# A hybrid decoder layer on 8 cores: scores of a head pair in its even slot, sums in its odd slot, key and value chunks of the own tile in turn

## The chip, the cores and the metric

The kernel runs on the 8 cores of one Trainium2 chip (two dies of four cores), every core with the same program and its own slice of the data. The cores don't talk to each other. A core has TensorE (PE, matmuls; its weight loads are shown as PEld), VectorE (DVE), ScalarE (ACT), GpSimd (POOL) and SyncE (SP), which issues the DMAs here. Each engine works through its own instructions in their order; semaphores hold an instruction back until another engine has got far enough. The time of a run is device microseconds (us) of the slowest core.

## What is computed

One layer of a decoder step: a prompt of 2048 tokens and, per core, one decoding sequence of 4 new tokens over a paged cache of 2048.

```python
q, k, v, u, vm = split_projection(rmsnorm(hp, norm_mix_g[i]), w_in[i])
o_sb = sb_prompt(q, k, v, sb_bias[i])              # stick-breaking attention, 8 heads of 64
o_mlp = chunk_mlp_prompt(u, vm, w_spatial[i], b_spatial[i])
hp = hp + mix_merge(o_sb, o_mlp, gn_sb[i], gn_mlp[i], w_out[i])
y, conv_p = conv_ffn(rmsnorm(hp, norm_ffn_g[i]), zero_prefix, w_up[i], conv_w[i], conv_b[i], w_down[i])
hp = per_layer_embedding(hp + y, p_prompt[i], norm_ple_g[i], w_ple_gate[i], w_ple_proj[i])

# stick_breaking: z = q k / 8 + bias;  mask = k_pos < q_pos
log_1mb = jnp.where(mask, jax.nn.log_sigmoid(-z), 0.0)
suffix = lax.cumsum(log_1mb, axis=3, reverse=True) - log_1mb
a = jnp.where(mask, jnp.exp(jax.nn.log_sigmoid(z) + suffix), 0.0)
o = jnp.einsum('bhqk,bkhd->bqhd', a, v)
```

The decoding rows go through the same steps, with the cached pages ahead of their own keys.

## The kernel before

A core owns 256 tokens of the prompt. Every matmul of a projection is made three times over operands that are split into a high and a low part (`split`, lines 703 to 706): ACT makes the high part (`high_in`, line 1280), DVE the low part (`low_in`, line 1595), and PE waits for the low one.

**The head of the program.** SP issues the loads of the core's own tokens (`x_own`, four chunks) and of the weights, 512 KB a chunk: key chunks K0 to K3, then value chunks V0 to V3, then the query chunks Q0 to Q3. K0 comes as two halves. PE makes all four key chunks (8 steps of 12 matmuls with 262 columns), then all four value chunks (8 steps of 6 matmuls with 512 columns). Ahead of the last value chunk it turns the root of the mean squares into a row (`root_row(0)`, lines 731 to 737). Then come the decoding rows of the values (`decode_rows`, lines 745 to 748) and the query chunks. DVE copies the row out (`root_row_out`, line 1611), scales the keys with it (`keys_out`, line 1622, four instructions) and only then makes the low parts of the query chunks (line 1595, `s_lo`).

**The attention.** 8 tiles of 256 keys by 8 heads are 64 units; PE goes through them in slots n = 0 to 66. Tile j = n // 8, head = n % 8; two heads are a pair. A slot of PE holds, in this order: the scores of unit n (`scores`, 4 matmuls, lines 860 and 861), a piece of the next tile's key and value projection (`project`, 24 matmuls, in the last tile `mlp_half`, 12), the transposes of unit n - 2 (`turns`, line 907), what two tables put into the slot (`BANK2`, `BANK7`: the halo rows with `halo_sums` line 947 and `halo_scores` line 933 in even slots, `halo_turns` line 939 in odd ones, and the decoding steps `few_...`), and in an even slot from n = 4 on the sums of a pair (`sums`, line 923, both heads of pair (n - 4) / 2).

Behind the scores of a unit ACT makes two sigmoids (`rest` line 1391, `beta` line 1394), DVE a running product (`scan`, line 1724), POOL a multiplication (`weigh`, line 620), PE the transposes, ACT or DVE a copy of them (`turn_out`, lines 1400 and 1730), PE the sums. DVE's own order for n is: in an odd n the addition of a pair's sums (`add_sums((n - 5) // 2)`, lines 1737 and 1740); then `keys_out` (line 1629, heads 1 to 4) or in the last tile `add_half` (line 1812); `add_halo` (line 1765); `scan(n)`; `turn_out(n - 2)` for odd n; then the low parts of keys, tokens and weights. The projection in the slots of heads 2 and 4 takes a PSUM bank that `keys_out` of head 1 and of head 3 sets free (`wait_bank_5_6`). In the last tile `mlp_half(mt)` waits in the same way for `add_half(mt - 2)`.

**The feed-forward part.** PE makes the blocks of the up-projection two by two (gate side, up side). Between block 3 and block 4 stands one matmul that spreads the mean of squares (`mean_of_squares`, line 1149); ACT takes its root, DVE inverts it, and everything that reads the gate banks waits for that.

Of the kernel before, what the change touches and what calls it, by code (L numbers as in the profile page):

```python
# [35 lines left out]
K0, V0, Q0, U0, VM0, OUT0 = 0, 4, 8, 12, 16, 20  # L36
# [21 lines left out]
UNITS = HEADS * TILES  # L58
# [10 lines left out]
def build_program():  # L69
# [185 lines left out]
    def sems(names):  # L255
# [39 lines left out]


    BANK7 = {"rs0": -3, "u3": -2, "rs1": -1, "mix0": 0, "mix2": 2, "om_cols": 6, "om_row": 10,
             "few_z0": 18, "few_z1": 27, "few_total": 30, "few_back": 32, "few_turn": 35, "few_turn_new": 37,
             "few_sum0": 38, "few_sum1": 47, "few_merge": 51, "halo_merge": 60}
    BANK2 = {}  # L300
    for t in range(1, TILES):
# [28 lines left out]

    def slot_of(n):
        return STREAM[n - Q0]

    def own_loads(n):
        return sum(slot_of(m) == slot_of(n) for m in range(Q0, n + 1))
# [92 lines left out]
    with ctx, nc.Block() as block:  # L428

        @block.sync  # L430
        def _(sp):
            def load_w(n):
                if n < Q0:
                    sp.dma_start(land_of(n)[:, :], weights[n]).then_inc(w_landed[n], 16)
                elif n < OUT0:
                    earlier = [m for m in range(Q0, n) if slot_of(m) == slot_of(n)]
                    if earlier:
                        sp.wait_ge(*q_or_u_used(earlier[-1]))
                    sp.dma_start(land_of(n)[:, :], weights[n]).then_inc(s_landed[slot_of(n)], 16)
                else:  # L440
                    if n >= OUT0 + RING and n != APART and n not in EARLY:
                        sp.wait_ge(*used(n - RING))
                    sp.dma_start(land_of(n)[:, :], weights[n]).then_inc(b_landed(n)[0], 16)

            def load_rows(g):

                if g >= 4:
                    sp.wait_ge(x_squared, 2 if g == 4 else 1 if g == 5 else g)
                rows = EXTRA_ROWS if g == EXTRA else P
                sp.dma_start(x_row[g][0:rows, :], x_rows[g, 0:rows, :]).then_inc(x_row_loaded[g % 4], 16)  # L450
# [2 lines left out]
            sp.dma_start(cols[:, :], columns).then_inc(cols_loaded, 16)  # L453
            sp.dma_start(w_land[0][:, 0:BANK], weights[0, :, 0:BANK]).then_inc(k0_landed, 16)
            sp.dma_start(w_land[0][:, BANK:CHUNK], weights[0, :, BANK:CHUNK]).then_inc(w_landed[0], 16)
            for c in range(1, 4):
                sp.dma_start(x_land[0][:, 2 * c:2 * c + 2, :], x_own[:, 2 * c:2 * c + 2, :]).then_inc(x_own_landed[c], 16)
                load_w(K0 + c)
            load_w(V0)
            load_rows(0)  # L460
            load_w(V0 + 1)
            sp.dma_start(ident[:, :], ident_in).then_inc(ident_loaded, 16)
            load_rows(1)
            load_rows(EXTRA)
            load_w(V0 + 2)
            sp.dma_start(consts[:, :], consts_in).then_inc(consts_loaded, 16)
            load_w(V0 + 3)
            for c in range(4):
                load_w(Q0 + c)
            sp.dma_start(far[:, :], far_in).then_inc(tables_loaded, 16)  # L470
# [231 lines left out]
        def _(pe):  # L702
# [5 lines left out]
            def block_of(n, k):  # L708
                hi, lo = split_of(n)
                return hi[:, k * P:(k + 1) * P], lo[:, k * P:(k + 1) * P]  # L710
# [4 lines left out]
                return hi[:, k * BANK + a:k * BANK + b], lo[:, k * BANK + a:k * BANK + b]  # L715

            def wait_w(n, kk):
                pe.wait_ge(w_lo_done, 2 * n + kk + 1)

            def x_of(t, k, a, b):  # L720
                return x_hi[t % 2][:, k, a:b], x_lo[t % 2][:, k, a:b]
# [1 line left out]
            def root_row(t):  # L723

                name = f"rs{t}"
                out, off = (bank[7], 0 if t else OWN0) if t < 2 else (bank[2], 0)
                pe.wait_ge(*before(name))
                pe.wait_ge(rs_made, root_made(t))
                first = 1 + 2 * t if t else 0
                for g in range(2):  # L730
                    last = nc.tensor.transpose(out[:, off + g * P:off + (g + 1) * P], rs_cols[:, first + g:first + g + 1].to_broadcast([P, P]), ident[:, :])
                if t == 0:
                    rows = DEC + HALO + STATE
                    stat = rs_cols[0:rows, EXTRA:EXTRA + 1].to_broadcast([rows, P])
                    nc.tensor.matmul(bank[7][:, 0:HALO], stat, ident[0:rows, DEC:DEC + HALO], start=True, stop=True)
                    nc.tensor.matmul(bank[7][:, DEC0 - STATE:DEC0], stat, ident[0:rows, DEC + HALO:rows], start=True, stop=True)
                    last = nc.tensor.matmul(bank[7][:, DEC0:N], stat, ident[0:rows, 0:DEC], start=True, stop=True)
                last.then_inc(ready(name)[0], 1)
# [17 lines left out]
            for c in range(4):  # L756
                for kk in range(2):
# [3 lines left out]
                    for mt in range(4):  # L761
                        last = split(bank[mt][:, OWN0:N], *rows_of(K0 + c, kk, mt * P, mt * P + P), *x_of(0, k, OWN0, N), k == 0, k == KD - 1)
                        if k == KD - 1:
                            last.then_inc(k_ready, 1)

            for c in range(4):
                if c == 3:
                    pe.wait_ge(ident_loaded, 16)
                    root_row(0)
                for kk in range(2):  # L770
                    k = 2 * c + kk
                    wait_w(V0 + c, kk)
                    for tt in range(2):
                        last = split(bank[5 + tt], *x_of(0, k, OWN0 + tt * P, OWN0 + (tt + 1) * P), *rows_of(V0 + c, kk), k == 0, k == KD - 1)
                        if k == KD - 1:
                            last.then_inc(v_ready, 1)
            pe.wait_ge(x_dec_made, 3)
            for k in range(KD):
                last = decode_rows(bank[4], V0 + k // 2, k)
            last.then_inc(v_dec_ready, 1)  # L780

# [309 lines left out]
            pe.wait_ge(ident_loaded, 16)  # L1091
            for n in range(UNITS + 3):
                j, head = n // HEADS, n % HEADS
                if n < UNITS:
                    scores(n)
                if n < UNITS - HEADS:
                    project(j + 1, head, 0)
                elif n < UNITS:
                    mlp_half(head)
                if n < UNITS - HEADS:  # L1100
                    project(j + 1, head, 1)
                if 2 <= n < UNITS:
                    turns(n - 2)
                if n < 4:
                    mix_chunk(n)
                in_bank2(n)
                in_bank7(n)
                if n == UNITS:
                    turns(n - 2)
                    sb_half(4, (0,))  # L1110
                    sb_half(0, (0,))
                    sb_half(1, (0,))
                if n == UNITS + 1:
                    turns(n - 2)
                    sb_half(2, (0, 1))
                    for mt in (4, 0, 1):
                        sb_half(mt, (1,))
                    sb_half(3, (0, 1))
                if n >= 4 and n % 2 == 0:
                    sums((n - 4) // 2)  # L1120

            for mt in range(5):
# [41 lines left out]
            for j in range(1, JF):  # L1164
                for side in range(1 if j == 1 else 0, 2):
                    n = UP0 + 2 * j + side
                    out = bank[MAIN[j % 4]] if side == 0 else bank[UP[j % 3]]
                    pe.wait_ge(b_lo_done, n - OUT0 + 1)
                    if side == 0:
                        pe.wait_ge(*((out_scaled, block_in(MAIN[j]) + 1) if j < 3 else (h_root, 1) if j == 3 else (gate_out, 2 * (j - 4) + 2)))  # L1170
                    else:
                        pe.wait_ge(*((out_scaled, block_in(UP[j]) + 1) if j < 3 else (f_done, j - 2)))

                    a = 0 if side == 0 else HALO
                    for k in range(KD):
                        last = split(out[:, a:N], *block_of(n, k), hn_hi[:, k, a:N], hn_lo[:, k, a:N], k == 0, k == KD - 1)
                    last.then_inc(gate_ready if side == 0 else up_ready, 1)
                    if j == 1:
                        mean_of_squares()

            pe.wait_ge(p_lo_done, 1)
            pe.wait_ge(h_root, 1)
# [84 lines left out]
        def _(act):  # L1267
# [60 lines left out]
            for c in range(4):  # L1328
                act.wait_ge(x_own_landed[c], 16)
                nc.scalar.activation(x_hi[0][:, 2 * c:2 * c + 2, :], x_land[0][:, 2 * c:2 * c + 2, :], ACT.Copy).then_inc(x_hi_done, 1)  # L1330
                high_in(K0 + c)
            high_in(V0)
            square_rows(0)
            high_in(V0 + 1)
            square_rows(1)
            high_in(V0 + 2)
            square_rows(EXTRA)
            high_in(V0 + 3)
            high_in(Q0)
            high_in(Q0 + 1)  # L1340
            values_out(0, 0)
# [248 lines left out]
        def _(dve):  # L1590
            def low_in(n):
                for kk in range(2):
                    dve.wait_ge(w_hi_done, 2 * n + kk + 1)
                    g, piece = G_MIX + 2 * (n % 4) + kk, slice(kk * BANK, (kk + 1) * BANK)
                    nc.vector.scalar_tensor_tensor(split_of(n)[1][:, piece], land_of(n)[:, piece], cols[:, g:g + 1], f32(split_of(n)[0][:, piece]),  # L1595
                                                   ALU.mult, ALU.subtract).then_inc(w_lo_done, 1)
# [46 lines left out]
            for c in range(4):  # L1643
# [1 line left out]
                ks = slice(2 * c, 2 * c + 2)  # L1645
                nc.vector.tensor_tensor(x_lo[0][:, ks, :], x_land[0][:, ks, :], f32(x_hi[0][:, ks, :]), ALU.subtract).then_inc(x_lo_done, 1)
                low_in(K0 + c)
            for c in range(4):
                low_in(V0 + c)

            nc.vector.tensor_copy(x_dec[:, :, 0:DEC], f32(x_hi[0][:, :, DEC0:N])).then_inc(x_dec_made, 1)
# [481 lines left out]
```

## Time and profile before

| what | value |
|---|---|
| three runs | 638.32, 639.60, 639.93 us (median 639.6) |
| the profiled execution, its own time | 638.26 us |
| its span, slowest core (5) | 636.7 us; all cores 633.1 to 636.7 |
| PE busy | 619.3 us, 97% of the span |
| DVE, ACT, POOL busy | 441.3 us (69%), 364.9 us (57%), 258.4 us (41%) |
| chain that ended last | PE 87%, DVE 4%, issue 4%, DMA 2%, ACT 2% |

The program starts about 1.6 us outside the span (638.26 against 636.7). On core 5 the stages of PE are: keys and values 7.8 to 38.0 us, queries and the mixer's inputs up to 86.8, the 64 attention slots up to about 385, the output projection up to about 398, the feed-forward part and the embedding up to the end.

### The profile page before, as it was taken

Reading aid. Unit: us, or ns where it says so; the run is one execution under the profiler, and the core shown is the slowest. Engines: PE = TensorE matmul, PEld = TensorE weight load, DVE = VectorE, ACT = ScalarE, POOL = GpSimd, SP = SyncE. Lnnn points to the kernel's source line nnn. Section 1 sums busy time; section 2 is a strip of 40 time slices with the busy share of each in tenths; the row PEclk is TensorE's granted clock in tenths of the full one; section 3 lists DMA queues with packets and bytes.
Section 4 is the critical chain, followed back from the end, with each engine's and each line's share of the span. In section 5 each row is a group of like instructions: output and inputs, shape, how many; then the busy total and the mean of one; then the engine's idle time right before and its main releaser. Section 6 shows DMA issues by size and latency. Waiting matters only on the chain.

```text
span 636.7 us, 14786 instructions; the slowest of 8 cores (633.1 to 636.7 us)
## 1 busy us (share of the span) xinstructions
PE 619.3 (97%) x4796; PEld 555.2 (87%) x4796; DVE 441.3 (69%) x708; ACT 364.9 (57%) x597; POOL 258.4 (41%) x422
## 2 busy tenths in 40 slices
PE   6999999999999999999999999999999999999996
PEld 6979788898878878879788888989999999999995
DVE  2669527747858687675857997689978778454564
ACT  4759355557555554646537766666656557443454
POOL 0111014467549568546632573435545443000010
PEclk9899999899999999999999999999999999999998
DMA  8964631052412416015133312565666666666402
GB/s 212 329 217 136 164 118 35 1 170 65 143 58 72 161 51 187 32 44 189 33 137 133 132 55 100 173 197 194 170 193 172 184 183 190 175 187 178 133 1 76
DMA packets 31458, 85.61 MB, mean 134 GB/s; under 512 B 3948, under 2 KB 12140, under 8 KB 31256
## 3 DMA queue, kind: packets, MB, share of 16 engines
q1 hardware_dynamic: 28824, 76.27, 38.7%
q0 software_dynamic: 2560, 8.39, 4.3%
q8 instruction: 42, 0.69, 0.4%
q14 instruction: 32, 0.26, 0.1%
HBM read 82.35 MB, written 2.30 MB: 133 GB/s over the span
## 4 chain that ended last, share of the span: by engine, by line
PE 87%; DVE 4%; issue 4%; DMA 2%; ACT 2%; SPq 0%; DVEq 0%; ACTq 0%
PE bank L704 23%; PE bank L705 22%; PE bank L706 22%; PE bank L923 5%; PE bank L907 4%; PE bank L860 3%; PE bank L861 2%; DMA w_land<-weights 2%; DVE rest L1724 1%; PE bank L947 1%; PE bank L958 1%; PE bank L987 1%; DMA s_land<-weights 1%; PE bank L746 1%; PE bank L933 1%
## 5 line engine op out<-in xcount | busy, mean ns | idle before, releaser
L620 POOL TENSOR_TENSOR beta<-beta,rest 128x512 f32<-128x512 f32 x64 | 77.3, 1208 | 114.5 <-DVE rest L1724 110.1
L704 PE MATMUL bank<-hn_hi,b_hi 128*128 128x262 f32 (+1 forms) x408 | 116.3, 285 | 1.5 <-DVE temp L1935 1.5
L1724 DVE TENSOR_TENSOR_SCAN rest<-rest 128x256 f32<-128x256 f32 x128 | 95.9, 789 | 30.3 <-ACT rest L1391 26.1
L706 PE MATMUL bank<-hn_hi,b_lo 128*128 128x262 f32 (+1 forms) x408 | 115.8, 284 | 0.0
L705 PE MATMUL bank<-hn_lo,b_hi 128*128 128x262 f32 (+1 forms) x408 | 115.5, 283 | 0.0
L1601 DVE TENSOR_TENSOR b_lo<-b_land,b_hi 128x1024 fp32r<-128x1024 f32 x80 | 97.3, 1234 | 14.3 <-ACT b_hi L1287 14.3
L1287 ACT ACTIVATE b_hi<-b_land 128x1024 fp32r<-128x1024 f32 x80 | 80.0, 1047 | 0.0
L704 PEld LDWEIGHTS bank<-hn_hi,b_hi 128*128 128x128 f32 x408 | 76.7, 188 | 2.6 <-issue 2.5
L704 PE MATMUL bank<-x_hi,w_hi 128*128 128x256 f32 (+1 forms) x256 | 73.4, 287 | 4.1 <-DVE w_lo L1595 4.1
L705 PEld LDWEIGHTS bank<-hn_lo,b_hi 128*128 128x128 f32 x408 | 77.0, 189 | 0.1
L706 PEld LDWEIGHTS bank<-hn_hi,b_lo 128*128 128x128 f32 x408 | 76.6, 188 | 0.0
L705 PE MATMUL bank<-x_lo,w_hi 128*128 128x256 f32 (+1 forms) x256 | 72.6, 284 | 0.0
L706 PE MATMUL bank<-x_hi,w_lo 128*128 128x256 f32 (+1 forms) x256 | 72.6, 284 | 0.0
L1391 ACT ACTIVATE rest<-bank,minus_bias 128x512 f32<-128x512 f32 x64 | 44.2, 691 | 41.0 <-PE bank L861 26.0
L704 PEld LDWEIGHTS bank<-x_hi,w_hi 128*128 128x128 f32 x256 | 48.9, 191 | 4.4 <-issue 4.4
L704 PE MATMUL bank<-w_hi,x_hi 128*128 128x512 f32 x128 | 51.2, 400 | 0.0
L685 POOL COPY last_rows<-temp 128x2 f32<-128x2 f32 x22 | 22.1, 1007 | 70.7 <-DVE temp L1919 70.7
L705 PE MATMUL bank<-w_lo,x_hi 128*128 128x512 f32 x128 | 50.7, 396 | 0.0
L706 PE MATMUL bank<-w_hi,x_lo 128*128 128x512 f32 x128 | 50.6, 395 | 0.0
L1400 ACT ACTIVATE aT<-bank 128x512 f32<-128x512 f32 x36 | 21.5, 598 | 49.9 <-PE bank L907 49.9
L705 PE MATMUL bank<-f_lo,b_hi 128*128 128x262 f32 x176 | 50.0, 284 | 0.0
L704 PE MATMUL bank<-f_hi,b_hi 128*128 128x262 f32 x176 | 49.9, 283 | 0.0
(310 smaller groups left out, 1612.6 us busy)
## 6 DMA issues: line engine op xcount, KB each, us to landing
b_land<-weights SPq DMA_DIRECT2D x80, 512.0 KB, 3.9
x_row<-x_rows SPq DMA_DIRECT2D x16, 512.0 KB, 9.5
x_land<-x_tiles SPq DMA_DIRECT2D x7, 1024.0 KB, 7.8
s_land<-weights SPq DMA_DIRECT2D x12, 512.0 KB, 8.6
w_land<-weights SPq DMA_DIRECT2D x7, 512.0 KB, 11.1
early_land<-weights SPq DMA_DIRECT2D x3, 512.0 KB, 5.7
x_land<-x_own SPq DMA_DIRECT2D x4, 264.0 KB, 9.6
x_res<-x_own SPq DMA_DIRECT2D x1, 1056.0 KB, 5.5
```

Source lines behind the costliest of these rows:

```text
L620: nc.gpsimd.tensor_tensor(beta[n % 3][:, :, :], beta[n % 3][:, :, :], rest[n % 3][:, :, 1:TILE + 1], ALU.mult).then_inc(weighed, 1)
L685: nc.gpsimd.tensor_copy(last_rows[:, j, 0, :], gate_t[j % 3][:, OWN0 + OWN - 2:OWN0 + OWN])
L704: nc.tensor.matmul(out, stat_hi, mov_hi, start=first, stop=False)
L705: nc.tensor.matmul(out, stat_hi, mov_lo, start=False, stop=False)
L706: return nc.tensor.matmul(out, stat_lo, mov_hi, start=False, stop=last)
L907: last = nc.tensor.transpose(bank[3][:, kb * TILE + i * P:kb * TILE + (i + 1) * P], beta[n % 3][:, i, kb * P:(kb + 1) * P], ident[:, :])
L923: last = nc.tensor.matmul(bank[4][HD * e:HD * e + HD, seen], v[j % 2][:, kb, (2 * p + e) * HD:(2 * p + e + 1) * HD], aT[(2 * q + e) % 3][: ...
L1287: nc.scalar.activation(split_of(n)[0][:, :], land_of(n)[:, :], ACT.Copy).then_inc(b_hi_done, 1)
L1391: nc.scalar.activation(rest[n % 3][:, :, 0:TILE], z, ACT.Sigmoid, bias=minus_bias[:, head:head + 1], scale=-1.0).then_inc(rest_out, 1)
L1400: nc.scalar.activation(aT[n % 3][:, :, :].rearrange("k b q -> k (b q)"), bank[3], ACT.Copy).then_inc(turned_out_act, 1)
L1601: nc.vector.tensor_tensor(lo[:, :], land_of(n)[:, :], f32(hi[:, :]), ALU.subtract).then_inc(b_lo_done, 1)
L1724: nc.vector.tensor_tensor_scan(back, back, back, rest[n % 3][:, i, TILE:TILE + 1], ALU.mult, ALU.min).then_inc(scanned, 1)
```

## The change

Five edits. (1) SP loads V0 behind K0 and V1, V2, V3 behind K1, K2, K3; ACT and DVE split them in that order and PE multiplies in that order. The token rows, the identity and the constants are loaded around them in another order. (2) `root_row(0)` moves from ahead of the last value chunk into the middle of the decoding rows. (3) An even attention slot makes the scores of both its own unit and the next one; an odd slot makes none. (4) The sums of pair q move from slot 2q + 4 to slot 2q + 5, behind the transposes and the table's step there; the last three pairs stay in even slots. The table moves `few_back` from slot 32 to 34 and `few_turn` from 35 to 36. (5) `mean_of_squares` moves into the middle of block 3, behind 12 of its 24 matmuls. No instruction is added or removed on any engine.

```diff
-"few_z0": 18, "few_z1": 27, "few_total": 30, "few_back": 32, "few_turn": 35, "few_turn_new": 37,
+"few_z0": 18, "few_z1": 27, "few_total": 30, "few_back": 34, "few_turn": 36, "few_turn_new": 37,
...
+            load_w(V0)
             for c in range(1, 4):
                 sp.dma_start(x_land[0][:, 2 * c:2 * c + 2, :], x_own[:, 2 * c:2 * c + 2, :]).then_inc(x_own_landed[c], 16)
                 load_w(K0 + c)
-            load_w(V0)
-            load_rows(0)
-            load_w(V0 + 1)
-            sp.dma_start(ident[:, :], ident_in).then_inc(ident_loaded, 16)
+                load_w(V0 + c)
+                if c == 1:
+                    load_rows(0)
...
             for k in range(KD):
+                if k == 4:
+                    pe.wait_ge(ident_loaded, 16)
+                    root_row(0)
                 last = decode_rows(bank[4], V0 + k // 2, k)
...
-                if n < UNITS:
+                if n < UNITS and n % 2 == 0:
                     scores(n)
+                    scores(n + 1)
...
-                if n >= 4 and n % 2 == 0:
+                if 5 <= n < UNITS - 2 and n % 2:
+                    sums((n - 5) // 2)
+                elif n >= UNITS - 2 and n % 2 == 0:
                     sums((n - 4) // 2)
...
                         last = split(out[:, a:N], *block_of(n, k), hn_hi[:, k, a:N], hn_lo[:, k, a:N], k == 0, k == KD - 1)
+                        if j == 1 and k == 3:
+                            mean_of_squares()
                     last.then_inc(gate_ready if side == 0 else up_ready, 1)
-                    if j == 1:
-                        mean_of_squares()
```

On PE around slots 42 and 43 (line 907 transposes, 947 halo sums, 923 sums of a pair, 860 and 861 scores; the projection's 24 matmuls stand where "..." is) there stood before:

```order
L907 MATMUL bank3<-ident_sb_43,beta1_164 128x128 x4
L947 MATMUL bank2<-v1_157,halo_aT_70 32x128 x8
L923 MATMUL bank4<-aT2_168,v0_156 64x256
L923 MATMUL bank4<-aT0_166,v0_156 64x256
...
L860 MATMUL bank1<-keys1_155,q_hi_152 128x256
L861 MATMUL bank1<-keys1_155,q_lo_153 128x256
...
L907 MATMUL bank3<-ident_sb_43,beta2_165 128x128 x4
L860 MATMUL bank0<-keys1_155,q_hi_152 128x256
```

and now (the lines stand one further down in the changed file, `split` three):

```order
L908 MATMUL bank3<-ident_sb_43,beta1_164 128x128 x4
L948 MATMUL bank2<-v1_157,halo_aT_70 32x128 x8
L707 MATMUL bank6<-x_hi0_120,w_hi0_78 128x256
...
L908 MATMUL bank3<-ident_sb_43,beta2_165 128x128 x4
L924 MATMUL bank4<-aT2_168,v0_156 64x256
L924 MATMUL bank4<-aT0_166,v0_156 64x256
...
L861 MATMUL bank0<-keys1_155,q_hi_152 128x256
L862 MATMUL bank0<-keys1_155,q_lo_153 128x256
...
L861 MATMUL bank1<-keys1_155,q_hi_152 128x256
```

The sums have left the even slot, where they stood behind the halo sums, for the end of the odd one, and the scores into bank 1 have left the odd slot for the next even one.

On DVE nothing moves in these slots but the step of `few_back`. At the head its row of low parts (`x_lo` tokens, `w_lo` 86 to 89 keys, 90 to 93 values) was before:

```order
L1646 TENSOR_TENSOR x_lo_122<-x_land_124,x_hi_120 128x528
L1595 SCALAR_TENSOR_TENSOR w_lo_86<-w_land_94,cols,w_hi_78 128x512 x2
...
L1595 SCALAR_TENSOR_TENSOR w_lo_87<-w_land_95,cols,w_hi_79 128x512 x2
...
L1595 SCALAR_TENSOR_TENSOR w_lo_90<-w_land_98,cols,w_hi_82 128x512 x2
...
L1611 COPY rs<-bank 128x264
L1622 TENSOR_TENSOR kT<-bank,rs 128x262 x4
L1595 SCALAR_TENSOR_TENSOR s_lo_112<-s_land_118,cols,s_hi_106 128x512 x2
```

and is now:

```order
L1649 TENSOR_TENSOR x_lo_122<-x_land_124,x_hi_120 128x528
L1598 SCALAR_TENSOR_TENSOR w_lo_86<-w_land_94,cols,w_hi_78 128x512 x2
L1598 SCALAR_TENSOR_TENSOR w_lo_90<-w_land_98,cols,w_hi_82 128x512 x2
...
L1598 SCALAR_TENSOR_TENSOR w_lo_87<-w_land_95,cols,w_hi_79 128x512 x2
...
L1614 COPY rs<-bank 128x264
L1625 TENSOR_TENSOR kT<-bank,rs 128x262 x4
L1598 SCALAR_TENSOR_TENSOR s_lo_112<-s_land_118,cols,s_hi_106 128x512 x2
```

The first value chunk now stands ahead of the second key chunk, and the row, the keys and the first query chunk stand behind all of them, in the order they had.

## Rows read from the trace of the kernel before

**Rows 1.** Cores: span in us, mean granted clock; core 0.

```profile
core 0: 636.4 us, clock 0.993
```

**Rows 2.** Timeline of PE, core 5, head: start, us, line, idle before and its releaser.

```profile
10.03 0.36 PE L704 MATMUL bank<-x_hi,w_hi 128*128 128x262 f32 x1 [0.50 <-DVE w_lo L1595]
...
15.30 0.36 PE L704 MATMUL bank<-x_hi,w_hi 128*128 128x262 f32 x1 [3.58 <-DVE w_lo L1595]
...
16.25 0.42 PE L705 MATMUL bank<-x_lo,w_hi 128*128 128x262 f32 x1
...
34.05 0.38 PE L731 MATMUL bank<-ident_sb,rs_cols 128*128 128x128 f32 x2
...
41.71 0.28 PE L704 MATMUL bank<-x_hi,s_hi 128*128 128x264 f32 x1
```

**Rows 3.** Timeline of PE, core 0, head.

```profile
11.13 0.36 PE L704 MATMUL bank<-x_hi,w_hi 128*128 128x262 f32 x1 [1.52 <-DVE w_lo L1595]
...
14.84 0.36 PE L704 MATMUL bank<-x_hi,w_hi 128*128 128x262 f32 x1 [2.02 <-DVE w_lo L1595]
```

**Rows 4.** Timeline of DVE, core 5, head.

```profile
35.29 0.43 DVE L1611 COPY rs<-bank 128x264 f32<-128x264 f32 x1 [3.86 <-PE bank L737]
...
37.24 2.90 DVE L1595 SCALAR_TENSOR_TENSOR s_lo<-s_land,cols,s_hi 128x512 fp32r<-128x512 f32 x4
```

**Rows 5.** Timeline of PE, core 5, ends of slots 34, 39 and 40, start of 52.

```profile
255.28 0.60 PE L907 MATMUL bank<-ident_sb,beta 128*128 128x128 f32 x4
255.81 0.65 PE L947 MATMUL bank<-v,halo_aT 128*32 128x128 f32 x16
...
281.42 0.60 PE L907 MATMUL bank<-ident_sb,beta 128*128 128x128 f32 x4
281.77 0.36 PE L860 MATMUL bank<-keys,q_hi 128*128 128x256 f32 x1
...
285.18 0.60 PE L907 MATMUL bank<-ident_sb,beta 128*128 128x128 f32 x4
285.71 1.08 PE L923 MATMUL bank<-aT,v 128*64 128x256 f32 x8
286.72 0.39 PE L860 MATMUL bank<-keys,q_hi 128*128 128x256 f32 x1
...
340.13 0.36 PE L860 MATMUL bank<-keys,q_hi 128*128 128x256 f32 x1
```

**Rows 6.** Timeline of DVE, core 5, head 1 of a tile.

```profile
286.98 0.42 DVE L1740 TENSOR_TENSOR oT<-oT,bank 128x256 f32<-128x256 f32 x1 [2.07 <-PE bank L923]
287.32 0.42 DVE L1629 TENSOR_TENSOR kT<-bank,rs_tile 128x256 f32<-128x256 f32 x1
```

**Rows 7.** Who waited for whom on PE, core 5: us in total, times, longest.

```profile
PE bank L939 <- DVE few_scale L1787: 1.2, 1, 1.2
```

**Rows 8.** Timeline of DVE, core 5, units 51 and 52.

```profile
337.23 1.39 DVE L1724 TENSOR_TENSOR_SCAN rest<-rest 128x256 f32<-128x256 f32 x2 [0.55 <-ACT rest L1391]
339.65 0.69 DVE L1730 COPY aT<-bank 128x512 f32<-128x512 f32 x1 [1.03 <-PE bank L907]
...
342.79 1.39 DVE L1724 TENSOR_TENSOR_SCAN rest<-rest 128x256 f32<-128x256 f32 x2 [0.57 <-ACT rest L1391]
```

**Rows 9.** The chain that ended last, in order of time: start, us, what.

```profile
343.45 0.73 DVE rest L1724
...
366.05 0.67 DVE aT L1730
```

**Rows 10.** Timeline of PE, core 5, start of the up-projection.

```profile
411.00 0.39 PE L704 MATMUL bank<-hn_hi,b_hi 128*128 128x262 f32 x1
...
414.03 0.61 PE L1149 MATMUL bank<-sq,mean 128*128 128x264 f32 x2
...
424.81 0.36 PE L704 MATMUL bank<-hn_hi,b_hi 128*128 128x262 f32 x1 [1.47 <-DVE temp L1935]
```

**Rows 11.** Timeline of ACT, core 5, copy of the partial sums of squares.

```profile
411.20 0.39 ACT L1506 ACTIVATE sq<-bank 128x264 f32<-128x264 f32 x1 [2.94 <-PE bank L1142]
```

## What the change was predicted to do

> **What bounds the kernel now.** I read the spans of the cores first. Core 5 ends last and core 0 is 0.3 us behind it [rows 1], so a gain at the head of core 5 alone buys next to nothing; both have to gain. The page's busy table gives PE 97% of the span at nearly the full clock, and the chain of waits gives it 87%. So PE sets the time: what counts is PE's own instructions, the gaps between them, and the few places where PE waits. The timeline of PE shows these. At the head, core 5 waits 0.50 and then 3.58 us for low parts of key chunks [rows 2], core 0 waits 1.52 and 2.02 us [rows 3]. In the attention there is one wait of 1.2 us, on `few_scale` [rows 7]; in the feed-forward part one of 1.47 us [rows 10]. Between them are slots in which PE waits for nobody, but in which the step from one kind of matmul to the next has its price [rows 5]. One stretch is different: from 343 to 366 us the chain runs over DVE [rows 9], since the last tile's slots are short.
>
> The profiled execution took 638.26 us, 1.3 below the median of the three runs and just under the fastest of them. I make the sum against 638.26 and put its result between the two baselines.
>
> **The head: chunks in turn.** On core 5 the second half of K0 starts at 10.03 and K1 at 15.30, 5.27 us later. 3.58 of that is waiting, so PE is done with K0 at 11.72 [rows 2]. Between the two lie 264 KB of tokens and 512 KB of weights. Now V0's 512 KB come first, without tokens: 2/3 of 5.27 us puts V0 at about 13.5, a wait of 1.8 instead of 3.58. On core 0 (3.71 us between 11.13 and 14.84, so 2.5 for V0) the wait is 0.8 instead of 2.02 [rows 3]. After that PE has two chunks of work for each pair that lands, as before in sum. Gain: 1.2 to 1.8 us, and as much as 3.6 if K1 keeps up behind V0.
>
> Against it stands `root_row`. It started at 34.05, and 4.08 us passed from there until the last low-part group of Q0 was ready: DVE copied the row at 35.29, scaled the keys with four instructions and began the low parts at 37.24; four of them take 2.90, so 0.73 for the first, and 0.1 for the hand-over [rows 4]. This lay under the last value chunk and the decoding rows, 41.71 - 34.05 = 7.66 us of PE [rows 2]. Now only the row itself (1.24 us until DVE's copy begins, about 1.1 of it PE's own) and half of the decoding rows (half of the 3.7 us from 38.0 to 41.71, so 1.86) cover it: 4.08 - 2.96 leaves a new wait of 1.1 us ahead of Q0. On core 5 right after the long wait a matmul took 0.42 us where 0.36 stands in the rows around it; I give the clock no gain. Net for the slowest core: **-0.8** (core 0 -0.1 to -0.8, core 5 -0.7; with both bounds -3.6 to +1.1).
>
> **Attention: sums in the odd slot.** The matmuls stay the same; the neighbours change. Transposes followed by scores start the next work after 0.35 us (281.42 to 281.77), transposes followed by sums or by the halo's sums after 0.53 (255.28 to 255.81, 285.18 to 285.71), and the sums give way to scores after 1.01 [rows 5]. In an even slot without a halo step the change only swaps: 0.53 moves to the odd slot, 0.35 to the even one. In an even slot with a halo step (14 in tiles 1 to 7; one is paired with an odd slot that has a step of the same kind already, so 13) the 0.53 behind the transposes stays for the halo, and the odd slot's 0.35 becomes another 0.53. 13 x 0.18, and 0.01 each for the halo's own way back, is **+2.5** (0.18 could be paid half: +1.2 to +3).
>
> The rows show a step between tile shapes 0.18 us dearer than one without. The Trainium skill, "TensorEngine Tiling (Array Packing)", section "Key Properties", says that changing the tiling mode drains the array; by that rule too every added change of shape has a price, and it speaks against this edit. The trace agrees by 0.53 against 0.35.
>
> **Keys behind the sums.** The projection in the slots of heads 2 and 4 needs the bank that DVE's `keys_out` of heads 1 and 3 empties. On DVE that stands behind `add_sums`, which starts 0.26 us after the sums' slot ends (286.98 against 286.72), and ends in 0.34 more before `keys_out` starts, which takes 0.42 [rows 5, 6]. Before, the sums ended a slot earlier, so a whole odd slot covered this. Now they end where the next even slot begins. `keys_out` is done 0.26 + 0.34 + 0.42 = 1.02 into it, 1.15 with a hand-over; PE comes to the projection behind eight scores, about 1.05 into it (twice the 0.5 us of four). That is 0.10 of wait, and I add 0.07 for PE to start again: 0.17 x 12 (heads 2 and 4 in the six tiles that have a next projection and sums of their own) = **+2.0** (0 if DVE is 0.1 quicker, +4.5 if every step costs 0.2 more).
>
> **`few_back` and `few_turn` later.** The halo's transposes waited 1.2 us for DVE's `few_scale` [rows 7]. With the step one even slot later that wait is gone; the moved steps break other rows of matmuls, for which I give 0.3 back: **-0.9** (-1.2 to 0).
>
> **Last tile.** Its slots are 2.4 to 5 us, and DVE is the chain from 343 to 366 [rows 9]. Now `add_sums(23)` can begin only when slot 51 is over, 340.13 + 0.26 [rows 5], and `scan(51)` and `turn_out(49)` stand behind it: 340.39 + 0.76 for addition and the copy beside it [rows 6] + 1.39 + 0.69 [rows 8] = 343.2, where `turn_out(49)` ended at 340.34: 2.9 late. DVE had 0.57 us to spare ahead of `scan(52)` [rows 8]. So DVE enters its own critical stretch 2.3 us late and stays so up to 366. Behind it come the same waits on sums for `add_half` of the mixer's blocks, which PE waits for; I give them 0.9: **+3.2** (0 if the earlier scores of odd units let DVE and ACT make up for it, +5 if every odd slot adds a wait).
>
> **Mean of squares earlier.** ACT's copy, which the matmul needs, ends at 411.59 [rows 11]. The block starts at 411.00 and the matmul stands at 414.03 behind 24 others [rows 10]; behind 12 it is at 412.5, with its operand there. Everything that reads it comes 1.5 us sooner, and the wait of 1.47 goes: **-1.35** (0 to -1.5).
>
> Sum: -0.8 + 2.5 + 2.0 - 0.9 + 3.2 - 1.35 = +4.65. On 638.26 this is 642.9, on the median 644.25; between them I put the forecast at **643.6**.
>
> **The rivals.**
>
> *DVE keeps up* (not slower). Scores of odd units come a slot earlier, so ACT's sigmoids for them are never awaited (DVE idled 0.55 for them ahead of `scan(51)` [rows 8]). If that is enough, "keys behind the sums" and "last tile" cost nothing: the sum is -0.55, so 637.7 to 639, no change. For it: DVE is busy 69% and most slots have slack. Against it: the two places are set by the order on DVE, not by its load.
>
> *The head gives all* (faster). If V0 lands so soon that PE never waits behind K0, the head gives 3.6 on core 5 and 2.0 on core 0, the clock doesn't fall (12 matmuls at 0.06 each, 0.7), and DVE keeps up as above: -2.0 + 2.5 - 0.9 - 1.35 - 0.7 = -2.45, so 635.8 to 637.1. For it: the waits sit on the chunks whose order is changed. Against it: bytes and queue are the same, and V0 needs its own 512 KB.
>
> *The clock falls too* (worse). After the waits at the head a row stood 0.42 for 0.36 [rows 2]. If new idle time in the last tile lets the clock fall there as well, the 22.6 us from 343.45 to 366.05 [rows 9] get 0.06/0.36 longer, 3.8 us on top of the sum: about 647.4. The point from which it decides is a wait of PE there as long as the 3.58 at the head; the slots' own waits should be shorter.
>
> *The change doesn't do what it says*: scores of the odd unit could be held back by a bank not yet free. The order on PE is fixed, so a wait would then appear in front of the second scores in every even slot; 0.1 each over 32 slots would give 3 us, and the time stays in the range.
>
> **How the numbers follow.** Forecast 0.53, DVE keeps up 0.24, head gives all 0.16, clock falls 0.07. A measurement of this kernel tells 0.3% from no change, 1.9 us: faster is below 637.7, slower above 641.5. Forecast and worse case lie above (some of the forecast's lower end falls into "same", some of the second case below 637.7): faster 0.18, same 0.24, slower 0.58. The range has to take in the whole of "DVE keeps up" and the clock's case, and leaves half of "head gives all" out: 636.5 to 647.5. The forecast's own range is 641 to 646.
>
> **What would show it.** Head: PE's waits at the first V0 matmul of about 1.8 on core 5 and 0.8 on core 0, and one of 1.1 ahead of the first query matmul. Halo slots: odd slots behind them 0.18 longer. Heads 2 and 4: short waits of PE on the key copy, a dozen. Last tile: PE's waits on the transposes' copies and the mixer's additions, and DVE idle for the sums ahead of `add_sums` in odd units. The waits for `few_scale` and for the feed-forward's inverse gone. I am wrong if odd slots show no wait behind DVE (then DVE keeps up), or if the scores on core 0 and 5 start over 2 us earlier than before.

## The result and the profile after

| | before | after |
|---|---|---|
| median of the runs | 639.65 us (638.32 to 639.93) | 652.38 us (650.04 to 653.74) |
| ratio to before | | 1.020, 95% interval 1.017 to 1.023 |
| the profiled execution, its own time | 638.26 us | 650.04 us |
| span of core 5 | 636.7 us | 647.9 us |
| PE, DVE, ACT, POOL busy, slowest core (5, then 6) | 619.3, 441.3, 364.9, 258.4 us | 624.5, 439.5, 362.0, 261.0 us |

The forecast was 643.6, its range 636.5 to 647.5. The direction was right, the size was not: 12.7 us on the medians, where the sum said 4.65. (In two experiments below, on the change of shapes and on tables and mean of squares, at least half of the executions fell in the chip's slower state, so that single times of fast ones stand there instead of a ratio; core 5, whose timelines are read, was not slowed.) All cores agree; the slowest is now core 6, and core 5, from which the rows of before come, stays within half a microsecond of it:

```profile
core 0: 648.1 us, clock 0.992
...
core 5: 647.9 us, clock 0.994
core 6: 648.4 us, clock 0.995
```

Who PE waited for on core 5 after the change (us in total, times, longest; lines stand one to five further down than before):

```profile
PE bank L734 <- POOL rs_cols L590: 4.3, 3, 2.0
PE bank L707 <- DVE s_lo L1598: 2.4, 2, 1.2
PE bank L707 <- DVE h L1814: 2.2, 2, 1.1
...
PE bank L707 <- DVE w_lo L1598: 1.6, 2, 1.3
PE bank L934 <- DVE kT L1632: 1.5, 2, 1.2
PE bank L908 <- DVE aT L1732: 0.9, 1, 0.9
```

Gone are the waits on `few_scale` [rows 7] and behind the mean of squares [rows 10]. The first row is the largest, and none of the steps of the prediction has it: PE waits three times for POOL, for the root `rs_cols` of a later tile's tokens. The row of `kT` is new too: the halo's scores wait for a key copy.

The timelines of PE on core 5 were laid beside each other pair of slots by pair of slots. They split the change of its span (11.2 us) as follows; the column "forecast" is the term of the sum, for the head the part of core 5:

| where | forecast | measured on core 5 |
|---|---|---|
| start of the scores | -0.7 (-0.8 in the sum) | -2.2 (mean of the cores -0.6) |
| pairs of slots with a halo step: change of shapes | +2.5 | +2.0 |
| the same pairs: projection behind the key copy | +2.0 | +2.8 |
| the same pairs: halo's scores behind the key copy | none | +1.5 |
| root's row behind POOL (slots 14, 22, 30) | none | +4.9 |
| `few_` steps (slots 32 to 37) | -0.9 | -1.3 |
| last tile, slots 56 to 61 | +3.2 | +4.0 |
| from slot 62 on (mean of squares) | -1.35 | -1.0 |

The rest, 0.5 us, lies in small changes of the other pairs. The split between the second, third and fifth row uses the experiments below.

**Where the root is lost.** DVE on core 5 in units 11 and 12 (start, us, what; idle before and its releaser):

```profile
145.01 0.43 DVE L1739 COPY oT<-bank 128x256 f32<-128x256 f32 x1 [5.57 <-PE bank L924]
145.35 0.41 DVE L1632 TENSOR_TENSOR kT<-bank,rs_tile 128x256 f32<-128x256 f32 x1
...
145.88 1.38 DVE L1726 TENSOR_TENSOR_SCAN rest<-rest 128x256 f32<-128x256 f32 x2
...
151.66 1.23 DVE L1609 TENSOR_TENSOR x_lo<-x_land,x_hi 128x1024 fp32r<-128x1024 f32 x1
...
159.33 1.23 DVE L1609 TENSOR_TENSOR x_lo<-x_land,x_hi 128x1024 fp32r<-128x1024 f32 x1
```

DVE stands idle for 5.57 us with the scan of unit 11 queued behind an addition whose sums are not made yet. POOL waits for that scan, and its root waits on POOL. POOL of the kernel before, and then of the one after, core 5:

```profile
145.71 1.10 POOL L620 TENSOR_TENSOR beta<-beta,rest 128x512 f32<-128x512 f32 x1 [3.16 <-DVE rest L1724]
...
149.35 0.25 POOL L615 COPY rest<-carry 128x2 f32<-128x2 f32 x1
...
156.96 0.45 POOL L587 TENSOR_TENSOR rs_cols<-guess,guess_sq 128x2 f32<-128x2 f32 x1
```

```profile
147.47 1.10 POOL L623 TENSOR_TENSOR beta<-beta,rest 128x512 f32<-128x512 f32 x1 [3.05 <-DVE rest L1726]
...
151.86 1.06 POOL L618 COPY rest<-carry 128x2 f32<-128x2 f32 x1
...
154.69 1.09 POOL L623 TENSOR_TENSOR beta<-beta,rest 128x512 f32<-128x512 f32 x1 [0.27 <-POOL guess_sq L585]
...
159.34 1.26 POOL L590 TENSOR_TENSOR rs_cols<-guess,guess_sq 128x2 f32<-128x2 f32 x1
```

And PE around slots 12 and 14, first before, then after (the scores are the starts of the slots):

```profile
146.11 0.36 PE L860 MATMUL bank<-keys,q_hi 128*128 128x256 f32 x1
...
155.31 0.36 PE L860 MATMUL bank<-keys,q_hi 128*128 128x256 f32 x1
```

```profile
144.76 0.39 PE L861 MATMUL bank<-keys,q_hi 128*128 128x256 f32 x1
...
145.91 0.47 PE L707 MATMUL bank<-w_hi,x_hi 128*128 128x512 f32 x1
...
154.32 0.39 PE L861 MATMUL bank<-keys,q_hi 128*128 128x256 f32 x1
...
158.17 0.60 PE L908 MATMUL bank<-ident_sb,beta 128*128 128x128 f32 x4
160.75 0.40 PE L734 MATMUL bank<-ident_sb,rs_cols 128*128 128x128 f32 x2 [1.98 <-POOL rs_cols L590]
```

Before, POOL's multiplication for unit 11 began 0.40 us ahead of slot 12 (145.71 against 146.11), now 2.71 into it (147.47 against 144.76): 3.1 later. From there POOL needs 11.7 us to the end of `rs_cols` before (157.41), 13.1 now (160.60), without a gap worth the name: it works through two multiplications, three page loads and the root in its order. `rs_cols` ends 2.10 us into slot 14 before and 6.28 into it now, 4.2 later, and PE waits 1.98.

**The last tile.** PE, then DVE, core 5:

```profile
346.64 0.38 PE L861 MATMUL bank<-keys,q_hi 128*128 128x256 f32 x1
...
352.46 0.64 PE L934 MATMUL bank<-kT,qh 128*32 128x256 f32 x8 [1.21 <-DVE kT L1632]
...
378.95 0.36 PE L707 MATMUL bank<-mlp_hi,b_hi 128*128 128x264 f32 x1 [1.13 <-DVE h L1814]
...
386.60 0.36 PE L707 MATMUL bank<-mlp_hi,b_hi 128*128 128x264 f32 x1 [1.07 <-DVE h L1814]
```

```profile
349.07 0.67 DVE L1732 COPY aT<-bank 128x512 f32<-128x512 f32 x1
...
382.27 0.42 DVE L1742 TENSOR_TENSOR oT<-oT,bank 128x256 f32<-128x256 f32 x1 [2.36 <-PE bank L924]
382.61 0.42 DVE L1814 TENSOR_TENSOR h<-x_res,bank 128x264 f32<-128x264 f32 x1
...
385.89 0.42 DVE L1814 TENSOR_TENSOR h<-x_res,bank 128x264 f32<-128x264 f32 x1
```

`turn_out(49)` ends at 349.74, 3.1 us into slot 52; before, it ended 0.2 us into it [rows 5, 8]. Later DVE is idle for 2.36 us ahead of an addition, and the mixer's block that PE needs at 386.60 is added at 385.89, a whole unit's work behind it.

### The profile page after: what moved, and what is told of

It is laid out like the page before. It is cut to its first block, busy times and chain, and to the rows that moved or that the text cites. A ratio compares the mean times of both kernels' runs of the same rounds, so it can differ in the third digit from the quotient of the medians.

```text
span 648.4 us, 14786 instructions; the slowest of 8 cores (646.7 to 648.4 us)
## 1 busy us (share of the span) xinstructions
PE 624.5 (96%) x4796; PEld 555.2 (86%) x4796; DVE 439.5 (68%) x708; ACT 362.0 (56%) x597; POOL 261.0 (40%) x422
## 4 chain that ended last, share of the span: by engine, by line
PE 81%; DVE 5%; issue 5%; POOL 4%; DMA 2%; ACT 2%; SPq 0%; DVEq 0%; POOLq 0%; ACTq 0%
PE bank L707 22%; PE bank L709 21%; PE bank L708 21%; PE bank L924 4%; PE bank L908 3%; PE bank L861 2%; POOL pages L627 2%; DMA w_land<-weights 2%; PE bank L862 2%; DVE rest L1726 1%; DVE b_lo L1604 1%; POOL rs_cols L590 1%; PE bank L959 1%; PE bank L988 1%; PE bank L948 1%
## 5 line engine op out<-in xcount | busy, mean ns | idle before, releaser
L1726 DVE TENSOR_TENSOR_SCAN rest<-rest 128x256 f32<-128x256 f32 x128 | 99.6, 818 | 4.9 <-ACT rest L1394 4.3
L1742 DVE TENSOR_TENSOR oT<-oT,bank 128x256 f32<-128x256 f32 x28 | 11.7, 420 | 67.3 <-PE bank L924 63.6
L707 PE MATMUL bank<-w_hi,x_hi 128*128 128x512 f32 x128 | 52.9, 413 | 0.0
```

The costliest lines, as they stand in the source:

```text
L707: nc.tensor.matmul(out, stat_hi, mov_hi, start=first, stop=False)
L1726: nc.vector.tensor_tensor_scan(back, back, back, rest[n % 3][:, i, TILE:TILE + 1], ALU.mult, ALU.min).then_inc(scanned, 1)
```

## Experiments

Times are medians; a ratio is to the kernel before on the same chip at the same time (about 639 us). The kernels did not all run on the same chip, so two of them are compared by their ratios.

**Taking the sums back.** The changed kernel with

```diff
-                if 5 <= n < UNITS - 2 and n % 2:
-                    sums((n - 5) // 2)
-                elif n >= UNITS - 2 and n % 2 == 0:
+                if n >= 4 and n % 2 == 0:
                     sums((n - 4) // 2)
```

> The changed kernel with the sums back at the end of the even slot; the paired scores, the head, the table and the earlier mean of squares stay as changed. Theory (the sums in the odd slot cost everything, since DVE's additions are queued ahead of key copies, scans and mixer additions): the waits on POOL's rs_cols (4.3 us), the key copy (1.5) and the mixer's additions (2.0) vanish, and what is left is before with the gains of head, table and mean: 634 to 637 us. Rival (the paired scores disturb ACT, DVE and POOL): those waits stay and the time is over 647.

634.98 us, ratio 0.994 (0.993 to 0.996). None of the three kinds of waits is left; the pairs of slots 4 to 30 take what they took before, within 0.05 us, but for that of slots 6 and 7. There the granted clock of core 5 was 0.57 from 122 to 126 us before, near the lower of its two levels (1.2 of 2.4 GHz), behind 32 matmuls of one column; now it is 1.00, which makes 1.5 us. That is no gain of this edit, as it changes from core to core: four of eight cores have the fall before, four in the changed kernel and five here. The paired scores disturb nobody, and with the sums in their old place the rest of the change is a gain.

**Moving the sums alone.** The opposite: the kernel before with that piece of the change and the two table entries, which the later sums need.

> The kernel before with the sums in the odd slot and the two table entries moved with them; scores not paired, head and mean of squares as before. Theory (the sums alone): the same waits on rs_cols, key copy and mixer additions as in the changed kernel, without its gains at the head (1.4) and at the mean (1.2): 653 to 656 us. Rival (the paired scores are needed for the loss): 637 to 641.

659.41 us, ratio 1.033 (1.030 to 1.035): more than expected by 3 us. PE's waits on core 5:

```profile
PE bank L704 <- DVE kT L1631: 5.1, 11, 0.5
...
PE bank L731 <- POOL rs_cols L587: 2.5, 3, 2.0
PE bank L704 <- DVE h L1814: 2.4, 5, 0.5
```

The sums alone make the loss, and without paired scores it is larger: the projection in heads 2 and 4 then stands behind four scores, not eight, and waits 0.42 to 0.53 us for the key copy each time. The eight scores are a cover. In the changed kernel they hid all but the last tenths.

**The place of the addition on DVE.** In the changed kernel, PE untouched:

```diff
-                if n >= 5 and n % 2 == 1:
-                    add_sums((n - 5) // 2)
                 if n < UNITS - HEADS and 1 <= head < 5:
                     keys_out(j + 1, head - 1)
...
                 if n % 2 == 1 and 0 <= n - 2 < UNITS - HEADS:
                     turn_out(n - 2)
+                if n >= 5 and n % 2 == 1:
+                    add_sums((n - 5) // 2)
```

> The changed kernel with DVE's addition of a pair's sums moved behind the scan and the copy of transposes of the same odd unit, nothing moved on PE. Theory (it is the place of the addition on DVE): scans, key copies and mixer additions no longer stand behind the sums; the waits on rs_cols, the key copy and the mixer's additions go, what stays is the dearer change of shapes (about 2.4) and a copy of transposes that still waits for the sums to free its buffer: 640 to 643 us. Rival (POOL itself is too full there, with its page loads beside DVE's scans): the three waits on rs_cols stay within 1 us of 4.3, 648 or more.

638.54 us, ratio 1.000 (0.998 to 1.002). By the ratios (1.020 for the changed kernel) 12.6 us come back from one line's place, more than I expected. POOL, core 5, units 11 and 12:

```profile
144.60 1.09 POOL L623 TENSOR_TENSOR beta<-beta,rest 128x512 f32<-128x512 f32 x1 [2.55 <-DVE rest L1726]
...
148.20 0.20 POOL L618 COPY rest<-carry 128x2 f32<-128x2 f32 x1
...
155.46 0.20 POOL L590 TENSOR_TENSOR rs_cols<-guess,guess_sq 128x2 f32<-128x2 f32 x1
```

The waits on `rs_cols` and the key copy are gone, that on the mixer's additions is 1.2 us, and POOL's chain from the multiplication to the root is 11.1 us long. What stays against the kernel with the sums in the even slot is 0.2 us in nearly every pair with a halo step (2.0 in sum, and 2.0 to 2.1 on every core), and 1.4 in the last tile.

**Key copy and mixer's addition ahead of the sums' addition**, scan and copy of transposes still behind it:

```diff
-                if n >= 5 and n % 2 == 1:
-                    add_sums((n - 5) // 2)
                 if n < UNITS - HEADS and 1 <= head < 5:
                     keys_out(j + 1, head - 1)
                 if UNITS - HEADS < n <= UNITS:
                     add_half(n - (UNITS - HEADS) - 1)
+                if n >= 5 and n % 2 == 1:
+                    add_sums((n - 5) // 2)
```

> The changed kernel with DVE's key copy, or in the last tile the addition of a mixer block, ahead of the addition of a pair's sums; scan and copy of transposes stay behind it. Theory (two separate prices behind one instruction): the projections' late starts (about 2.5 us), the halo's waits on the key copy (1.5) and the last tile's waits on mixer additions (2.0) go, and the three waits on POOL's rs_cols (4.3), whose chain runs over the scan, stay: 645 to 647.5 us. Rival (all waits hang together on DVE being late as a whole): the waits on key copies stay within 1 us, 650 or more; or the waits on rs_cols go as well, under 643.

646.58 us, ratio 1.012 (1.008 to 1.016). PE's waits, core 5:

```profile
PE bank L734 <- POOL rs_cols L590: 3.9, 3, 1.8
...
PE bank L707 <- DVE h L1814: 2.2, 2, 1.1
...
PE bank L934 <- DVE kT L1632: 1.2, 2, 1.1
```

The time is in the range, but by another sum than I gave. The late starts of the projections went, 0.1 to 0.3 us in each of the pairs concerned, and the waits for POOL stayed, as said. The waits on the mixer's additions stayed as well, and most of the halo's: those stand in the next even unit, behind a scan and a copy that are themselves behind the addition. It is not only the neighbour of the addition that is late but all that follows.

**POOL's root one head earlier**: the changed kernel with both parts of `root_of` ahead of the multiplication of head 4.

> The changed kernel with the second part of POOL's root taken from behind the multiplication of head 4 to directly behind its first part, one head earlier. Theory (the root is late because it stands on POOL behind a multiplication that waits for a late scan): the three waits of the row on rs_cols (4.3 us) go and nothing else changes: 647 to 648.5 us. Rival (the root is late because its input, the sums of squares, or POOL's own load is late): the waits stay over 3 us in sum and the time stays at 651 to 653.

647.99 us, ratio 1.014 (1.012 to 1.016), 3.8 less than the changed kernel by the ratios. No wait on `rs_cols` is left on PE, and the pairs of slots 14, 22 and 30 take what they took before, within 0.05 us on core 5. So the input of the root was there; its place behind a late scan was the cause. But the expectation that nothing else changes failed: PE waits for DVE's copy of transposes 2.8 us on core 5 for 0.9, and the pairs of slots 16, 24 and 32 get longer by 2.0 to 2.5 us in sum on every core. Why the copy is late there stays open. That the time fell into the range although half of the gain came back is partly luck.

**The change of shapes.** The kernel with the late addition, and the sums of those pairs in the even slot whose even slot holds a halo step.

> The kernel with the late addition, and with the sums back in the even slot for those pairs alone whose even slot holds a halo step (heads 2 and 4 of each tile); the other pairs stay in the odd slot. Theory (each halo slot pays 0.18 to 0.2 us, since the array changes its tile shape once more for each pair when the sums don't stand beside the halo's): pairs of slots with a halo step get 0.2 shorter than with the late addition alone, 0.0 against before, 11 to 13 of them: 2 to 2.6 us less, 636 to 637. Rival (the 0.2 is the price of sums in front of scores, whatever stands ahead): those pairs stay 0.2 above before, 638 to 639.

636.92 us, a single time (before: 638.06 and 639.71). The time lies in the range of the theory and under that of the rival, but it is one execution. The timelines of PE are plainer: the pairs of slots 12, 18, 20, 28, 42 to 44 and 50 to 52, which stood 0.1 to 0.2 us over before with the late addition, are within 0.05 of it. The end of slot 13 with the late addition, and then the ends of slots 12 and 13 in this kernel:

```profile
153.75 0.60 PE L908 MATMUL bank<-ident_sb,beta 128*128 128x128 f32 x4
154.28 1.08 PE L924 MATMUL bank<-aT,v 128*64 128x256 f32 x8
155.29 0.39 PE L861 MATMUL bank<-keys,q_hi 128*128 128x256 f32 x1
```

```profile
148.91 0.64 PE L934 MATMUL bank<-kT,qh 128*32 128x256 f32 x8
149.49 1.08 PE L924 MATMUL bank<-aT,v 128*64 128x256 f32 x8
...
153.40 0.60 PE L908 MATMUL bank<-ident_sb,beta 128*128 128x128 f32 x4
153.76 0.36 PE L861 MATMUL bank<-keys,q_hi 128*128 128x256 f32 x1
```

0.53 us from transposes to sums there, 0.36 from transposes to scores here, and the sums right behind the halo's scores come after 0.58, what the projection took in their place (0.57 in the changed kernel). The rival is out by a second reading too: with the late addition the pairs whose even slot holds no step at all (8, 16, 24, 40, 48, 54) have their sums in front of the scores and are within 0.03 us of before.

What the 0.18 consists of is not shown in full. In the changed kernel on core 5, PE goes from the four transposes to any other tile shape in 0.52 to 0.56 us and to scores or a projection in 0.35 to 0.39. To another product with the identity, of the same tile shape (`rs_cols`, `halo_b`), it goes in 0.43 to 0.44. So a step can be dearer by about 0.09 us without a change of shape; 0.18 is the price against scores or a projection.

**The rest of the change.** Three kernels without the moved sums: scores taken apart again; the two edits of the head alone; tables and mean of squares alone.

> The kernel with the sums in the even slot (head, table and mean of squares as changed), and with the scores taken apart again, each unit in its own slot. Theory (pairing scores changes only who waits behind it, and with sums in the even slot nobody does): 635 to 636, within 0.7 us of the kernel with paired scores. Rival (paired scores are a gain of their own, since they save changes of operands): 637 or more.

635.47 us, ratio 0.994 (0.992 to 0.996), the ratio of the kernel with paired scores. Pairing is worth little by itself.

> The kernel before with the first two edits alone: key and value chunks in turn, the root's row inside the decoding rows. Theory: a wait of 1.1 us ahead of the first query chunk appears on every core, PE's waits on key and value chunks shrink more than that on the slowest cores, the scores of the slowest core start 0.8 to 1.8 us earlier, and the time is 637 to 638.5. Rival (the loads only arrive as fast as before, so the wait moves to V0 and K1): the scores of the slowest core start no earlier, 639 to 640.5.

639.35 us, ratio 0.999 (0.996 to 1.001): not to be told from no change. The new wait ahead of the first query chunk is there on every core; the scores start at 84.4 to 87.1 us, against 84.4 to 86.8 before. Between executions with the same head one core's start moves by up to 3.5 us (core 6: 84.4 before, 87.9 in the kernel with tables and mean of squares alone), more than the edit does. Both the landing of the loads and the clock take part: that late start follows a wait of 3.75 us, and the granted clock from 8 to 45 us was 0.91, against 1.00 before. Neither of my two theories is excluded by the time. The slowest core starts no earlier (87.1 us, against 86.8), as the rival says, but one execution does not decide it.

> The kernel before with the two table entries moved (few_back to slot 34, few_turn to 36) and the mean of squares behind 12 matmuls of block 3; head, scores and sums as before. Theory: the wait on few_scale (1.2) goes, 0.6 is given back where few_turn now breaks slot 36, and the wait of 1.5 behind the mean of squares goes: 2.2 to 2.5 us less, 636.5 to 637.3. Rival (the gains of the kernel with the sums in the even slot come from the head): 638.5 or more.

636.99 and 637.32 us (before: 638.06 and 639.71). By the timelines the pairs 32 to 36 are 1.3 us shorter, and the waits on `few_scale` and behind the mean of squares are gone. On core 5 the first of them gives 1.3 us and the second 1.1, of the 4 us by which the kernel with the sums in the even slot is faster; two single times are too few to say it of the time.

**The root's row earlier**, on top of the kernel with the sums in the even slot: `root_row(0)` behind two steps of the decoding rows instead of four.

> The kernel with the sums in the even slot, and the root's row two steps of decoding rows earlier (behind two of eight, not four). Theory (the wait ahead of the first query chunk is the row's chain over DVE, 4.08 us, less what PE has behind it): 0.93 us more cover, the wait of 1.1 becomes 0.2 unless POOL's root is not there yet: 634.0 to 634.8. Rival (the wait is on the low parts' inputs, not on the row): it stays at 1.1, no change.

634.47 us, ratio 0.993 (0.991 to 0.995), the fastest median here and below both kernels. The first query matmul of core 5, before this step (the changed kernel) and with it:

```profile
34.90 0.38 PE L734 MATMUL bank<-ident_sb,rs_cols 128*128 128x128 f32 x2
...
39.09 0.36 PE L707 MATMUL bank<-x_hi,s_hi 128*128 128x264 f32 x1 [1.12 <-DVE s_lo L1598]
```

```profile
35.29 0.38 PE L734 MATMUL bank<-ident_sb,rs_cols 128*128 128x128 f32 x2
...
39.69 0.36 PE L707 MATMUL bank<-x_hi,s_hi 128*128 128x264 f32 x1 [0.39 <-DVE s_lo L1596]
```

The wait shrinks by 0.7 us on core 5, and to 0.2 on cores 0 to 3. In time the step can't be told from the kernel without it (634.98, ratio 0.994).

## Why the prediction was wrong

**The step that failed** is "Keys behind the sums", in its scope: it asked who waits for `keys_out` behind the addition and stopped there. The rule it used was right, DVE works in order and an addition that waits for sums at the end of a slot holds all behind it. But behind it stands the whole unit: the key copy, the scan, the copy of transposes, the next unit's key copy. "Last tile" has the scan behind the addition, but for the last tile alone; in the tiles ahead of it the prediction put this at nothing, without a reason. The scan feeds POOL, and on POOL stands the root of a later tile's tokens, which PE turns into a row in slots 14, 22 and 30. This chain over three engines cost 4.9 us, its halo branch 1.5. Neither was in the sum nor in a rival, although the trace of before shows the chain: POOL works from the multiplication at 145.71 to the root at 157.41 nearly without a gap. With these two terms the sum is 4.65 + 6.4 = 11.05, against 11.2 measured on core 5; that it fits so closely is partly chance, as the head misses by 1.5 us one way and the projection and the last tile by 0.8 each the other way; on the medians the change is 12.7.

**Head.** The new wait of 1.1 us came as worked out: 1.12 on core 5, 1.11 to 1.12 on every core (its parts add up to 4.02 and not 4.08, so 1.06). At V0, where I had 1.8 us on core 5 and 0.8 on core 0, PE goes on without a wait on either (11.20 and 11.45 us); but behind V0 there is one on K1:

```profile
15.53 0.36 PE L707 MATMUL bank<-x_hi,w_hi 128*128 128x262 f32 x1 [1.31 <-DVE w_lo L1598]
...
16.45 0.28 PE L708 MATMUL bank<-x_lo,w_hi 128*128 128x262 f32 x1
```

So part of the 3.58 [rows 2] moved to the next chunk. "I give the clock no gain" was wrong on core 5: before, the granted clock was 0.51 from 16.1 to 19.6 us, the lower level, behind that wait, and the 24 matmuls of K1 took 4.51 us; now it stays at 1.00 and they take 2.99. These 1.5 us are as much as the start of the scores is early beyond the forecast. They are no sure gain of the edit: cores 3, 5 and 7 have this fall before and no core has it after, but with the head alone cores 2 and 4 have it. Nor does the term of -0.8 follow from its own parts, which give -0.7 on core 5 and -0.1 to -0.8 on core 0. That it is a gain at all the experiment with the head alone doesn't show.

**Shapes.** 2.0 for 2.5, with 0.18 a step where it occurs: right. I left out one pair whose odd slot holds a step already; the rows show three: the pairs of slots 26 and 50 cost 0.03 and 0.10 us only, and that of slot 36 gets 0.16 shorter.

**Projection behind the key copy.** 2.8 for 2.0: the right mechanism. In head 4 it came as worked out: the projection starts 1.15 us into slot 12 (145.91 against 144.76), 0.1 late. In head 2 the pairs are 0.25 to 0.29 us longer than with the late addition, for 0.17 in the sum, so the price was sized too small there. **Few steps** -1.3 for -0.9, **mean of squares** -1.0 for -1.35: right within a few tenths.

**Last tile.** 4.0 for 3.2: its cause is the one named, additions waiting for sums ahead of the scan, the copy and the mixer's blocks; the late addition takes 3.1 of it away.

**Rivals.** "DVE keeps up" is about what the late addition makes of the kernel: 638.5, inside the 637.7 to 639 given for it, though its last tile is still 0.9 us longer than before on core 5. As the kernel stands the order on DVE decided, as was said against it. "The head gives all" and "the clock falls too" did not come: the mean clock is 0.992 to 0.997 on all cores.

## What to carry to other kernels

When work that an in-order engine waits for is moved later, list everything queued behind the waiting instruction up to the next one that waits for the same, and follow each of them over the other engines until it comes back to the engine that sets the time; one step is not enough. A consumer that nobody is in a hurry for belongs at the end of its group in such a queue: here its place alone was worth 12.6 us. And keep matmuls of like tile shape beside each other where the order is free; each further change had a price of 0.18 us here, against a step to scores or a projection.

## What the runs showed of the hardware

I had not expected that POOL's small copies can get five times longer. In the changed kernel a copy of 128x2 began at 151.86, 0.2 us behind DVE's subtraction of 128x1024 (151.66, 1.23 long), and ended with it: 1.06 for 0.25 before and 0.20 with the late addition. `rs_cols` began at 159.34, 0.01 behind the next such subtraction, and took 1.26, for 0.45 and 0.20. These two instructions are 1.6 us longer than before. The rest of POOL's chain is 0.2 us shorter in sum, as others of its small instructions took longer before, so the chain is 1.4 us longer, a third of the 4.2 us by which the root came late in slot 14. It is nothing that only the changed kernel has: before, a copy of 128x2 that began at 360.43, in the middle of another such subtraction (359.69, 1.88 long), took 1.18 us and ended with it. The Trainium skill, "SBUF — State Buffer", section "SBUF: two separate sides", says that VectorE and GpSimd share a pair of ports as an exclusive lock: whichever starts first holds it for its whole instruction, a VectorE instruction with two inputs in SBUF against a GpSimd instruction that reads SBUF. The subtraction has two such inputs and began first each time, and the rows agree with that; no run here took the subtraction away to test it.
